# Hybrid decoder trunk: a fifth pair of blocks by seven products, gating values ahead of the attention, four recurrence blocks between its steps

## The chip, the core and the metric

The kernel runs on one core of a Trainium2 chip. The metric is the device time of one execution in microseconds (us), lower is better. All arithmetic is in float32. A matmul of the program shows as two matmul records in the trace, each with its weight load; counts below are counts of records unless they say "of the program".

## The reference

Two layers, a prompt of 1024 rows and 8 single-row samples (1032 columns together, T in the kernel). Per layer:

```
h = RMSNorm_pre(x) * (1 + scale) + shift
P = h @ W_in                       # 3008 columns, split:
#   q_down 384 | kv_down 256 | k_rope 64 | mla_gate 512 | rw_in 896 | rw_gate 256 | gm_u, gm_v, gm_gate 256 each
A = silu(mla_gate) * latent_attention(rms(q_down), ckv, kpe)    # 4 heads, causal softmax over 1024 keys
B = silu(rw_gate)  * rwkv7(rw_in)                               # recurrence: r, k, v, decay, rate
C = silu(gm_gate)  * (gm_u * (Ws @ layernorm(gm_v) + b))        # chunked gating, 128 rows a chunk
x = x + gate * RMSNorm_post(concat(A, B, C) @ W_out)
```

The samples attend over paged caches. New cache rows, states and shifts are outputs too.

## The kernel before

The activations `hT` lie transposed in SBUF: 8 tiles of 128 features by 1032 columns. `W_in` is cut into blocks of 128 output columns (`BLOCKS`, lines 56 to 63), each 128x1024, which SP loads one after another into a ring of four places (`ring`, loop at line 636). The order is q0 to q2, g0 to g3 (the attention's gates), rw0, gv0 and gv1 (the gating values gm_v), rw1 to rw6 (rows of the recurrence), gg, gu, rg.

The first 2\*NPAIR blocks go two at a time through `pair(m)` on TensorE. A pair is 2 weight halves by 2 halves of the 1032 columns, multiplied in the manner of Strassen and Winograd: seven products in place of eight, each in two parts of four matmuls of 258 columns (line 687), into six PSUM banks. VectorE forms the sums of weights (lines 1212 to 1219) and adds the partial results (lines 1226 to 1241); ScalarE copies two of the products (lines 1018 and 1023) and then squares or gates what is done in `after(m)`. The sums of activations T1 to T4 are formed once.

Then come the rotary queries, the heads' queries, the keys and values, and after them one stage in which TensorE, ScalarE and VectorE all follow one list written out by hand, `plan`. Its entries are:

- F: half of the work of a job, 4 matmuls of the program. A job is a third (344 columns) of one of the remaining blocks (line 887), or one 128-row tile of gv0 and gv1 together (256 columns, line 876). E is the copy of a finished job out of PSUM, by ScalarE (line 1072) for recurrence blocks, by VectorE with layer norm statistics (lines 1366 to 1370) for gating values.
- S: scores of two query tiles of one head (lines 904 and 907). MX: mask, maximum and bias on VectorE (lines 1387 to 1391). EX: the exponential on ScalarE (line 1083). NO: division by the sum on VectorE (lines 1395, 1397). T: transposes on TensorE (line 924), copied out of PSUM by ScalarE (line 1093). PV: the weighted values (lines 932, 934), gated on VectorE (line 1404).
- VN: the row normalisation of three tiles of the gating values (line 1378), after which GpSimd applies gain and bias.

There are 16 steps, u = 0 to 15. A step is S(u+1), MX of its two tiles m and m+1, then twice (T, EX and NO of one tile each), then PV(u). In steps 0 to 6 ScalarE does EX(m) ahead of the copy of T(2u), from step 7 on behind it. Score widths are 128 and 256 for u+1 below 4, then 384 and 512, 640 and 768, 896 and 1024. Each step has four slots for F: a before T(2u), b before T(2u+1), c before PV(u), d after it. `share` spreads `left` halves evenly over the 64 slots. `left` is what remains after the four halves fed beside the first scores and with 36 kept for what follows the attention. Before, that is 90 - 4 - 36 = 50.

In the late steps (n of 16 and more) T(2u+1) uses the same PSUM bank as T(2u), and waits for ScalarE's copy of it.

Of the kernel before, what the change touches and what calls it, by code (L numbers as in the profile page):

```python
# [37 lines left out]
KAPPA = float(np.exp(np.float64(-0.5)))  # L38
NEG = -1.0e30
CH = T // 3  # L40
NPAIR = 4
HT, QT = T // 2, T // 4

V_BADA, V_PRE, V_POST, V_QN, V_MU, V_W0, V_A0, V_KK, V_KA, V_RK, V_LG, V_LB, V_W00, V_B0 = (
# [10 lines left out]

BLOCKS = ([(f"q{i}", i * 128, 128) for i in range(3)]
          + [(f"g{i}", 704 + i * 128, 128) for i in range(4)]
          + [(f"rw{i}", 1216 + i * 128, 128) for i in range(1)]
          + [(f"gv{i}", 2624 + i * 128, 128) for i in range(2)]
          + [(f"rw{i}", 1216 + i * 128, 128) for i in range(1, 7)]  # L60
          + [(f"gg{i}", 2880 + i * 128, 128) for i in range(2)]
          + [(f"gu{i}", 2368 + i * 128, 128) for i in range(2)]
          + [(f"rg{i}", 2112 + i * 128, 128) for i in range(2)])
# [39 lines left out]
def bass_hybrid_trunk(nc, a):  # L103
    with ExitStack() as ctx:
# [47 lines left out]
        ring = R1[:, 0:4096].rearrange("p (s k c) -> p s k c", s=4, c=P)  # L152
# [77 lines left out]
        with nc.Fori(0, DEPTH) as layer:  # L230
            lay = bass.ds(layer, 1)

            def dram(name):

                ap = a[name][lay]
                names = " ".join("abcdef"[:len(ap.shape) - 2])
                return ap.rearrange(f"o p {names} -> (o p) {names}")
# [262 lines left out]
            def part(b, hf, s):  # L500
# [9 lines left out]
            smlbank = lambda *n: PB[:, 6 + smlno[n] % 2, :]  # L510

            JOBS = [("gv", 8), ("gvs", 0)] + [("gv", t) for t in range(8)] \
                + [(f"rw{i}", c) for i in range(1, 7) for c in range(3)] \
                + [(n, c) for n in ("gg0", "gg1", "gu0", "gu1", "rg0", "rg1") for c in range(3)]
            jobno = {x: j for j, x in enumerate(JOBS)}
            jobbank = lambda j: PB[:, 6 + (len(sml) + j) % 2, :]
# [32 lines left out]
            plan = []  # L549
# [3 lines left out]
            def feed(n):  # L553
                for _ in range(n):
                    j, hf = halves.pop(0)
                    plan.append(("F", j, hf))
                    if hf:
                        plan.append(("E", j, 0))
                    if hf and JOBS[j + 1:] and JOBS[j + 1][0] == "gvs":
                        plan.extend([("F", j + 1, 0), ("F", j + 1, 1), ("E", j + 1, 0)])  # L560
# [1 line left out]
            def units(w):  # L562
                plan.extend(("U", w, 3 * f + c) for f in range(2) for c in range(3))

            feed(2)
            plan += [("warm", 0, 0), ("S", 0, 0), ("MX", 0, 0), ("MX", 1, 0)]
            feed(2)
            plan += [("EX", 0, 0), ("EX", 1, 0), ("NO", 0, 0), ("NO", 1, 0)]
# [1 line left out]
            for u in range(NU):  # L570
                share = [left * (4 * u + i + 1) // (4 * NU) - left * (4 * u + i) // (4 * NU) for i in range(4)]
                m = 2 * u + 2
                if m < NI:
                    plan += [("S", u + 1, 0), ("MX", m, 0), ("MX", m + 1, 0)]
                for e in range(2):
                    feed(share[e])
                    order = [("EX", m + e, 0), ("T", 2 * u + e, 0)]
                    plan += [x for x in (order if u + 1 < NSM else order[::-1]) if x[0] == "T" or m < NI]
                    if m < NI:
                        plan.append(("NO", m + e, 0))  # L580
                feed(share[2])
                plan.append(("PV", u, 0))
                if 10 <= u < 13:
                    plan.append(("VN", u - 10, 0))
                feed(share[3])
            plan += [("mix", 6, 0), ("mix", 2, 0), ("mix", 3, 0), ("kg", 0, 0), ("kg", 1, 0)]
            feed(6)
# [30 lines left out]
            with nc.Block() as block:  # L618
                @block.sync
                def _(sp):  # L620
# [12 lines left out]
                    for i in range(4, len(BLOCKS)):  # L633
                        name = BLOCKS[i - 4][0]
                        if i < 2 * NPAIR + 4:
                            sp.wait_ge(st_full, 14 * (i // 2 - 1))
# [3 lines left out]
                        if i == 5:  # L640
                            sp.dma_start(a["x_stream"][0, 0:S], a["x_prompt"]).then_inc(s_x0, 16)
                            sp.dma_start(a["x_stream"][0, S:T], a["x_sample"]).then_inc(s_x0, 16)
                        if i == 2 * NPAIR - 1:
                            sp.wait_ge(ckv_fin, 9)
# [4 lines left out]
                            sp.dma_start(a["kpe"][lay, S:T].rearrange("o p c -> (o p) c"), kpeo[0:NS, NT, 0:RP]).then_inc(s_out, 16)  # L649
                        if i == 2 * NPAIR + 3:  # L650
                            sp.dma_start(wuk, dram("w_uk")).then_inc(s_wkv, 16)
# [24 lines left out]
                def _(pe):  # L676
# [94 lines left out]
                    def q_rotary(t):  # L771
                        free_small("qp", t)
                        for k in range(3):
                            mm = pe.matmul(smlbank("qp", t)[0:rows(t), 0:256], qd[:, k, cols(t)], wuq[:, k, 512:768],
                                           start=(k == 0), stop=(k == 2))
                        mm.then_inc(sm_full, 1)
# [8 lines left out]

                    for m in range(NPAIR):
                        pair(m)
# [7 lines left out]
                    q_rotary(0)  # L795
                    pe.wait_ge(st_act, 4 * NPAIR)
                    pe.wait_ge(st_dve, 10 * NPAIR)
                    for t in range(1, 9):
# [63 lines left out]
                    def project(j, hf):  # L862
                        n, c = JOBS[j]
                        if hf == 0:
                            if j < 2:
                                pe.wait_ge(sm_free, len(sml) - 1 + j)
                            else:
                                pe.wait_ge(pj_free[j % 2], j // 2)
                            if c == 0 and n != "gvs":
                                for i in ([blkno["gv0"], blkno["gv1"]] if n == "gv" else [blkno[n]]):  # L870
                                    pe.wait_ge(win_in[i % 4], 16 * (i // 4 + 1))
                        for k in range(4 * hf, 4 * hf + 4):
                            if n == "gv":
                                w2 = ring[:, 0:2, k, :]
                                if c < NT:
                                    mm = pe.matmul(jobbank(j)[:, 0:256].rearrange("p (w c) -> p w c", w=2), hT[:, k, cols(c)], w2,  # L876
                                                   start=(k == 0), stop=(k == KT - 1))
                                else:
                                    g = 32 * (k % 4)
                                    mm = pe.matmul(jobbank(j)[g:g + 32, 0:256].rearrange("p (w c) -> p w c", w=2), hT[:, k, last32], w2,  # L880
                                                   start=(k < 4), stop=(k >= 4), skip_group_check=True)
                            elif n == "gvs":
                                if k == 4:
                                    pe.wait_ge(rows8_done, 3)
                                    mm = pe.matmul(jobbank(j)[0:NS, 0:256], pick8, gv8, start=True, stop=True)
                            else:
                                mm = pe.matmul(jobbank(j)[:, 0:CH], ring[:, blkno[n] % 4, k, :], hT[:, k, chunk(c)],  # L887
                                               start=(k == 0), stop=(k == KT - 1))
                        if hf == 1:
                            mm.then_inc(pj_full, 1)  # L890
                        elif j == len(JOBS) - 1:
                            mm.then_inc(hl_done, 1)
# [114 lines left out]
                def _(act):  # L1007
# [12 lines left out]
                    def whole(m):  # L1020
                        for s in range(2):
                            act.wait_ge(st_full, 14 * m + 5 + s)
                            act.activation(part(2 * m, 0, s), pairbank(0, s), ACT.Identity).then_inc(st_act, 1)

                    def after(m):
                        if m > 3:
                            return
                        act.wait_ge(st_dve, 10 * m + 10)
                        act.drain()
                        for b in (2 * m, 2 * m + 1):  # L1030
                            n = BLOCKS[b][0]
                            f = int(n[-1])
                            if n[0] == "q":
                                act.activation(qsq[:, f, :], qd[:, f, :], ACT.Square)
                                act.activation(qd[:, f, :], qd[:, f, :], ACT.Identity, scale=vec[:, V_QN + f:V_QN + f + 1]).then_inc(qg_done, 1)
                            elif n[0] == "g":
                                act.activation(mixT[:, f, :], mixT[:, f, :], ACT.Silu).then_inc(qg_done, 1)
# [5 lines left out]
                    for m in range(1, NPAIR):  # L1043
# [3 lines left out]
                            act.drain()  # L1047
                            latent_square(8).then_inc(sskv_done, 1)
                        whole(m)
                    after(NPAIR - 1)  # L1050
                    for h in range(H):
                        full(f"qn{h}")
                        act.activation(qT[:, h, :].rearrange("p (c t) -> p c t", c=3), bigbank(f"qn{h}"), ACT.Identity).then_inc(big_free, 1)
# [553 lines left out]
            Lo2, mxo, fw, gl2, w2 = (sm2[:, o:o + 2] for o in (48, 50, 52, 54, 56))  # L1607
            m1, nM, gl, rw, nmb = (sm2[:, o:o + 1] for o in (58, 59, 60, 61, 62))
# [44 lines left out]
            i = ACT_PLAN.index((0, "rw", "X2"))  # L1653
# [809 lines left out]
```

## Time and profile before

| | |
|---|---|
| median of 3 runs | 1921.95 us (1920.18 to 1926.05) |
| profiled execution, own time | 1925.26 us |
| its span, first to last instruction | 1923.3 us |
| busy: TensorE, VectorE, ScalarE, GpSimd | 94%, 50%, 27%, 9% |
| mean granted TensorE clock | 0.991 |
| the attention stage with its fill, layer 1 | 267.24 to 486.99 us from the span's start |
| the same in layer 2 | from 1217.11 us |

Times in the rows are microseconds from the span's start. A timeline row gives start, length, engine, line, operation, output from input, shapes and count; in brackets the idle time of that engine before it and what ended it. Matmul lengths overlap the next one, so the time of a stretch is read from start to start.

### The profile page before, as it was taken

How to read it: one execution, taken by the hardware profiler on the slowest of the kernel's cores; microseconds unless marked ns; L12 is line 12 of the kernel's file. 1: busy time of each engine (PE TensorE's matmuls, PEld its weight loads, DVE VectorE, ACT ScalarE, POOL GpSimd, SP SyncE). 2: the span in 40 equal slices, each digit the busy share in tenths (PEclk: the TensorE clock that was granted, in tenths of full speed). 3: DMA queues.
4: the chain of work that ended last, by engine and by line, in shares of the span. 5: the costliest groups of instructions: out<-in, count | busy, mean ns of one | idle time of the engine just before them, and what ended most of it. 6: DMA issues, size and time to landing. Idle time of an engine off the chain costs nothing. (4 is left out here: it accounts for less than half of the span.)

```text
span 1923.3 us, 46312 instructions
## 1 busy us (share of the span) xinstructions
PE 1808.6 (94%) x19472; PEld 1163.1 (60%) x19472; DVE 963.6 (50%) x2105; ACT 511.2 (27%) x1192; POOL 181.5 (9%) x175
## 2 busy tenths in 40 slices
PE   3999999999998999999969999999999989999998
PEld 2688666656665566654437885666566656666543
DVE  2423544232585877764243243532327767776642
ACT  3111112222322343322221211123225123433221
POOL 0000100002331200000000010000113340000000
PEclk9999999999999999999989999999999999999999
DMA  9231200000114666543160311010001157664440
GB/s 393 107 117 37 72 1 22 23 22 12 37 56 128 204 188 195 174 179 149 60 242 30 132 29 65 1 34 16 18 22 54 29 167 207 186 194 143 182 171 37
DMA packets 105547, 198.71 MB, mean 103 GB/s; under 512 B 17410, under 2 KB 87580, under 8 KB 101620
## 3 DMA queue, kind: packets, MB, share of 16 engines
q1 hardware_dynamic: 105332, 195.67, 30.8%
q8 instruction: 156, 2.56, 0.6%
q14 instruction: 59, 0.48, 0.1%
HBM read 182.81 MB, written 21.26 MB: 106 GB/s over the span
## 5 line engine op out<-in xcount | busy, mean ns | idle before, releaser
L887 PE MATMUL PB<-RB,R 128*128 128x344 f32 x1152 | 351.9, 455 | 0.0
L887 PEld LDWEIGHTS PB<-RB,R 128*128 128x128 f32 x1152 | 211.7, 190 | 110.8 <-issue 14.4
L1835 PE MATMUL PB<-WUQ,Q 32*32 32x256 f32 x5120 | 200.0, 384 | 17.3 <-DVE WUQ L2016 10.5
L2220 PE MATMUL PB<-RB,R 128*128 128x512 f32 x496 | 214.9, 593 | 0.0
L2016 DVE STREAM_TRANSPOSE WUQ<-RB 128x512 f32<-128x512 f32 x316 | 203.0, 680 | 13.7 <-DMA RB<-in_cache 10.2
L2220 PEld LDWEIGHTS PB<-RB,R 128*128 128x128 f32 x496 | 93.9, 190 | 115.9 <-issue 113.8
L1835 PEld LDWEIGHTS PB<-WUQ,Q 32*32 32x32 f32 x5120 | 88.7, 104 | 45.3 <-issue 24.1
L1072 ACT ACTIVATE R<-PB 128x344 f32<-128x344 f32 x60 | 27.5, 458 | 281.3 <-PE PB L887 281.3
L687 PE MATMUL PB<-RB 128*128 128x258 f32 x384 | 87.4, 381 | 0.0
L687 PE MATMUL PB<-RB,R 128*128 128x258 f32 x384 | 86.7, 382 | 0.0
L1387 DVE TENSOR_TENSOR PB<-PB,CST 128x128 f32<-128x128 f32 x64 | 18.8, 294 | 130.9 <-PE PB L907 130.4
L1083 ACT ACTIVATE R<-PB,sm,small 128x128 f32<-128x128 f32 (+3 forms) x64 | 53.3, 833 | 101.1 <-DVE sm L1391 100.4
L687 PEld LDWEIGHTS PB<-RB,R 128*128 128x128 f32 x384 | 72.3, 190 | 12.5 <-issue 2.1
L687 PEld LDWEIGHTS PB<-RB 128*128 128x128 f32 x384 | 72.8, 190 | 10.7
L729 PE MATMUL PB<-R,RB 128*128 128x320 f32 x256 | 71.1, 441 | 1.8 <-PEq L260 1.8
L904 PE MATMUL PB<-RB 128*128 128x128 f32 (+2 forms) x192 | 71.7, 496 | 0.0
L282 PE MATMUL PB<-R,WUQ 128*32 128x512 f32 x144 | 25.7, 699 | 43.9 <-DVE WUQ L334 41.9
L1856 PE MATMUL PB<-RB 128*32 128x256 f32 x1024 | 65.1, 388 | 0.9 <-ACT RB L1961 0.9
L729 PEld LDWEIGHTS PB<-R,RB 128*128 128x128 f32 x256 | 49.4, 194 | 22.7 <-issue 3.2
L876 PE MATMUL PB<-R,RB 128*128 128x256 f32 x256 | 61.0, 383 | 0.0
L2318 POOL TENSOR_TENSOR sm<-sm,small 128x1 f32<-128x1 f32 (+1 forms) x18 | 9.9, 548 | 538.3 <-DVE sm L2350 538.3
L1961 ACT ACTIVATE RB<-PB 64x256 f32<-64x256 f32 x128 | 48.3, 378 | 31.4 <-PE PB L1846 30.3
(394 smaller groups left out, 2783.8 us busy)
## 6 DMA issues: line engine op xcount, KB each, us to landing
RB<-in_cache SPq DMA_DIRECT2D x512, 160.0 KB, 2.6
R<-in_w_in SPq DMA_DIRECT2D x44, 512.0 KB, 3.9
R<-in_w_ada SPq DMA_DIRECT2D x14, 1536.0 KB, 10.8
RB<-in_w_ada SPq DMA_DIRECT2D x6, 1536.0 KB, 16.6
RB<-out_x_stream SPq DMA_DIRECT2D x2, 4096.0 KB
out_x_stream<-RB SPq DMA_DIRECT2D x16, 512.0 KB
RB<-in_x_prompt SPq DMA_DIRECT2D x1, 4096.0 KB
RB<-in_w_out SPq DMA_DIRECT2D x8, 512.0 KB, 3.9
```

Source lines behind the costliest of these rows:

```text
L687: mm = pe.matmul(pairbank(x, s), w[:, k, :], b[:, k, s * QT:(s + 1) * QT], start=(first and k == 0), stop=(k == 3), skip_group_check=True)
L729: mm = pe.matmul(smlbank("kv", t)[:, 0:KVW], hT[:, k, cols(t)], wkv_in[:, k, :], start=(k == 0), stop=(k == KT - 1))
L876: mm = pe.matmul(jobbank(j)[:, 0:256].rearrange("p (w c) -> p w c", w=2), hT[:, k, cols(c)], w2, start=(k == 0), stop=(k == KT - 1))
L887: mm = pe.matmul(jobbank(j)[:, 0:CH], ring[:, blkno[n] % 4, k, :], hT[:, k, chunk(c)], start=(k == 0), stop=(k == KT - 1))
L904: pe.matmul(sbank(2 * u + e)[:, c:c + w], qT[:, h, i * P:(i + 1) * P], kT[:, h, c:c + w], start=True, stop=False)
L1072: act.activation(to, jobbank(j)[:, 0:CH], fn).then_inc(pj_free[j % 2], 1)
L1083: act.activation(pbuf(n), sbank(n), ACT.Exp, bias=nbr[:, n:n + 1], scale=scq[:, i:i + 1], accum_out=Lr[:, n:n + 1]).then_inc(ex_done, 1)
L1835: mm = pe.matmul(PB[qp[o], 2 * (h % 2) + q % 2, 0:256], Q4[qp[q], g, :], k[qp[q], c], start=(g == 0), stop=(g == NB - 1), skip_group_check ...
L1856: mm = pe.matmul(PB[qp[c], 7, f * KVL:(f + 1) * KVL], PT[:, s, 32 * c:32 * c + 32], qpage(q)[:, (4 * s + c) % 8, RP:RP + KVL], start=(h == ...
L1961: op = act.activation(PT[hp[w], :, e * 64:(e + 1) * 64], t4[hp[e], :, w, :], ACT.Identity)
L2016: op = dve.transpose(KTr[:, n % 4], pages[:, :, fcol(rb):fcol(rb) + 32])
L2220: mm = pe.matmul(PB[0:n, 2 * (t % 2) + hf, :], mixT[:, k, cols(t)], wo[:, k, hf * 512:(hf + 1) * 512], start=(k == 0), stop=(k == 5))
```

## The change

Five pairs in place of four: rw1 and rw2 move up in the order and are made by `pair(4)`. The gating values move behind them, to ring places 2 and 3, and all of their jobs are fed ahead of the first scores. VN moves from steps 10 to 12 to steps 1 to 3. Of the recurrence blocks rw3 to rw6 are left for the stage. The number of halves becomes 78, of which 18 are fed before S(0), 2 beside it, 36 are kept, and `left` is 22. `after(3)` now runs inside pair 4; the call behind the loop, which would be `after(4)` and return at once, is gone.

```diff
-NPAIR = 4
+NPAIR = 5
 BLOCKS = ([(f"q{i}", i * 128, 128) for i in range(3)]
           + [(f"g{i}", 704 + i * 128, 128) for i in range(4)]
-          + [(f"rw{i}", 1216 + i * 128, 128) for i in range(1)]
+          + [(f"rw{i}", 1216 + i * 128, 128) for i in range(3)]
           + [(f"gv{i}", 2624 + i * 128, 128) for i in range(2)]
-          + [(f"rw{i}", 1216 + i * 128, 128) for i in range(1, 7)]
+          + [(f"rw{i}", 1216 + i * 128, 128) for i in range(3, 7)]
...
             JOBS = [("gv", 8), ("gvs", 0)] + [("gv", t) for t in range(8)] \
-                + [(f"rw{i}", c) for i in range(1, 7) for c in range(3)] \
+                + [(f"rw{i}", c) for i in range(3, 7) for c in range(3)] \
...
-            feed(2)
+            feed(18)
             plan += [("warm", 0, 0), ("S", 0, 0), ("MX", 0, 0), ("MX", 1, 0)]
             feed(2)
...
-                if 10 <= u < 13:
-                    plan.append(("VN", u - 10, 0))
+                if 1 <= u < 4:
+                    plan.append(("VN", u - 1, 0))
...
                             if n == "gv":
-                                w2 = ring[:, 0:2, k, :]
+                                w2 = ring[:, 2:4, k, :]
...
                         whole(m)
-                    after(NPAIR - 1)
```

## Rows read from the trace of the kernel before

**Rows 1.** The page: busy time by engine, and one costliest group.

```profile
PE 1808.6 (94%) x19472; PEld 1163.1 (60%) x19472; DVE 963.6 (50%) x2105; ACT 511.2 (27%) x1192; POOL 181.5 (9%) x175
L1072 ACT ACTIVATE R<-PB 128x344 f32<-128x344 f32 x60 | 27.5, 458 | 281.3 <-PE PB L887 281.3
```

**Rows 2.** Windows: pair 3; the attention stage; a stretch with the clock down.

```profile
168.00:192.20 24.20, 24.20 (x113) 21.11 (x114) 6.94 (x18) 3.56 (x6) 0.00 (x0) 1.00 0.14 44
267.20:487.00 219.80, 214.84 (x906) 142.15 (x906) 78.70 (x212) 55.80 (x129) 14.20 (x19) 1.00 0.06 17
600.00:620.00 20.00, 16.65 (x486) 9.26 (x474) 14.38 (x32) 5.21 (x13) 4.38 (x4) 0.83 0.62 180
```

**Rows 3.** Timeline: TensorE at the start of pair 3 and behind it.

```profile
167.95 3.73 PE L687 MATMUL PB<-RB,R 128*128 128x258 f32 x16
...
192.39 0.38 PE L758 MATMUL PB<-CST,R 128*128 128x128 f32 x2
```

**Rows 4.** Timeline: TensorE, a half of each kind and what follows.

```profile
278.64 1.89 PE L876 MATMUL PB<-R,RB 128*128 128x256 f32 x8
280.37 0.82 PE L904 MATMUL PB<-RB 128*128 128x128 f32 x4
...
418.04 2.48 PE L887 MATMUL PB<-RB,R 128*128 128x344 f32 x8
420.35 1.88 PE L904 MATMUL PB<-RB 128*128 128x512 f32 x4
```

**Rows 5.** Timeline: VectorE, first and last instruction for a gating value tile.

```profile
284.16 0.42 DVE L1366 COPY WUQ<-PB 128x256 f32<-128x256 f32 x1
...
285.17 0.18 DVE L1370 BATCH_NORM_AGGREGATE small<-small 128x2 f32<-128x6 f32 x1
```

**Rows 6.** Timeline: SP's queue behind the pairs.

```profile
203.01 1.95 SPq L639 DMA_DIRECT2D R<-in_w_in  x4
```

**Rows 7.** Timeline: scores of widths 128 and 256 end, then ScalarE.

```profile
281.75 0.33 PE L924 MATMUL PB<-CST,R 128*128 128x128 f32 x1
...
282.85 0.46 ACT L1083 ACTIVATE R<-PB,sm,small 128x128 f32<-128x128 f32 x1 [5.08 <-DVE sm L1391]
...
283.84 0.57 ACT L1083 ACTIVATE R<-PB,sm,small 128x256 f32<-128x256 f32 x1 [0.28 <-DVE sm L1391]
...
284.40 0.37 ACT L1093 ACTIVATE RB<-PB 128x256 f32<-128x256 f32 x1
```

**Rows 8.** Timeline: a step of widths 384 and 512; a later exponential.

```profile
307.24 1.99 PE L876 MATMUL PB<-R,RB 128*128 128x256 f32 x8
...
308.61 0.67 ACT L1083 ACTIVATE R<-PB,sm,small 128x384 f32<-128x384 f32 x1 [6.56 <-DVE sm L1391]
...
309.62 0.21 DVE L1391 TENSOR_SCALAR sm<-sm,small 128x1 f32<-128x1 f32 x1
...
311.13 0.60 PE L924 MATMUL PB<-CST,R 128*128 128x128 f32 x4
...
312.48 1.56 PE L932 MATMUL PB<-R,RB 128*128 128x256 f32 x6 [0.75 <-ACT R L1093]
...
337.68 0.77 ACT L1083 ACTIVATE R<-PB,sm,small 128x512 f32<-128x512 f32 x1
...
338.44 0.60 ACT L1093 ACTIVATE R<-PB 128x512 f32<-128x512 f32 x1
```

**Rows 9.** Timeline: late steps, with slot b empty, then with slot c empty.

```profile
411.22 0.71 PE L924 MATMUL PB<-CST,R 128*128 128x128 f32 x5
...
412.57 1.10 ACT L1083 ACTIVATE R<-PB,sm,small 128x896 f32<-128x896 f32 x1
412.66 0.84 PE L924 MATMUL PB<-CST,R 128*128 128x128 f32 x6 [0.73 <-ACT RB L1093]
...
431.48 1.04 PE L924 MATMUL PB<-CST,R 128*128 128x128 f32 x8
...
433.32 3.29 PE L932 MATMUL PB<-R,RB 128*128 128x256 f32 x14 [0.80 <-ACT R L1093]
```

## The prediction

> **What bounds the kernel now.** I read the page's busy shares first: TensorE works 94% of the span, VectorE 50%, ScalarE 27% [rows 1]. Then the windows, by stage. In the pairs TensorE has no idle time; in the attention stage it is busy 214.84 of 219.80 us at full granted clock, while VectorE has 78.70 and ScalarE 55.80 [rows 2]. So TensorE sets the time of both stages that the change touches, and any microsecond put on or taken off it there reaches the end: nothing that follows waits for another engine's work started earlier. Third, the timeline of the attention stage, for what the averages hide: where a slot has no fill, TensorE waits, with ScalarE named as the releaser [rows 8, 9]. Layer 2 repeats layer 1 to a few hundredths of a microsecond, so I work out one layer and double it.
>
> **Products.** Pair 3 runs from 167.95 to 192.39, 24.4 us [rows 3], for 112 records (7 products, 2 parts, 4 matmuls of the program). The six jobs of rw1 and rw2 are 12 halves; a half takes 420.35 - 418.04 = 2.31 us [rows 4], together 27.7. The new pair saves 3.3 us a layer on TensorE. Against this stand its own stalls, if any. In pair 3 VectorE works 6.94 us of 24.20 and ScalarE 3.56 [rows 2], and pair 4 adds the same kinds of work behind them; at the seam VectorE has one multiplication of the mask more, under a microsecond, and its first addition for pair 4 is due only after eight parts. I take 0 (bounds 0 and 1). `after(3)` moves into pair 4, where ScalarE is idle; where it stood before it held TensorE up nowhere, so 0.
>
> **Queues.** SP loads rw1 and rw2 when pair 2 is done, a whole pair (24 us) before use. Its waits for the latent rows and rotary keys now stand behind block 9. Before, SP was held there until 203.01, some 11 us behind the pairs, and then sent four loads at once [rows 6]; now this falls into pair 4, so gv0 and gv1 (blocks 10 and 11) come early, and rw3, rw4 and the key weights right behind the pairs. The outputs of latent rows, which VectorE must see gone before it writes values, go earlier relative to that too. No gain from it, since nobody waited. GpSimd's rotary keys and gains have no one waiting until after the attention: 0 (bounds -0.5 and +0.5).
>
> **Gating values ahead.** Their 16 halves of 1.73 us [rows 4] are the same work in another place. Alone, a tile costs TensorE 3.46 us and VectorE 1.19 [rows 5], with two banks, so it goes at TensorE's rate: 0. VectorE reaches the first scores' maxima perhaps 0.2 us late, and two recurrence halves beside them cover 4.6 us where two gating halves covered 3.5. VN moves to steps where VectorE has as much room as it had later (78.70 us of 219.80 over the stage [rows 2]); it can push a step's maxima back by a few tenths at most, and I leave it at 0 (bounds 0 and 1 a layer).
>
> **What is left to cover the attention's waits.** This is the step that decides. Between the scores and PV a step has a chain that does not shrink with the fill. For widths 128 and 256: scores end at 281.75, exponentials start 1.10 and 2.09 later, and the copy of T(2u+1), which ScalarE does behind both, ends 3.02 us after the scores [rows 7]. For 384 and 512: the first exponential starts 1.37 after 307.24, the second could at 2.6 (its bias instruction ends at 309.83), and exponential to end of copy takes 339.04 - 337.68 = 1.36, together 4.0 us [rows 8]. PV waits for this. In the meantime TensorE has its transposes, 0.38 or 0.76 us, and the fill in slots a to c. Before there were mostly two or three halves there. Afterwards 22 halves on 64 slots leave exactly one in a, b or c in each step, as I get by writing the shares out: step 0 c, 1 b, 2 a d, 3 c, 4 b, 5 a d, 6 c, 7 b d, 8 c, 9 b, 10 a d, 11 c, 12 b, 13 a d, 14 c, 15 b d. A half in d stands behind PV and covers nothing, since the next scores wait for exponentials that are done by then.
>
> Early steps (0 to 7): one half and the transposes are 2.7 or 3.1 us, against 3.02 or 4.0 plus 0.05 for the wait. Step 0 loses 0.4, step 3 (small transposes, wide scores) 1.1, steps 6 and 7 0.95 each. Where the half ends a job and stands in b (steps 1 and 4), ScalarE's copy of 0.46 [rows 1] comes ahead of the second exponential: 1.4 and 1.6. Where it stands in a (steps 2 and 5), T(2u) and its copy come late and the second exponential behind them: 1.2 and 1.7. Sum 9.3.
>
> Late steps (8 to 15): with b empty, T(2u+1) starts 1.44 us after T(2u) (412.66 - 411.22) where five transposes take 0.60 and seven 0.77, so 0.84 or 0.67 is lost [rows 9]; a half in c covers the rest. That is steps 8, 11 and 14: 2.35. With c empty, PV starts 1.84 after T(2u+1) (433.32 - 431.48) where the transposes take 0.87, so 0.97 is lost [rows 9]: steps 9, 12, 15: 2.9. With both empty (steps 10 and 13) both are lost, and the copy waits also for the exponential of 0.97 to 1.2 us that now falls between [rows 9]: 1.95 and 2.2. Sum 9.4.
>
> Together 18.7 us a layer. The kernel before, counted in the same way, has one slot empty in most steps and loses at six places of 0.84 to 0.97 and 0.5 at the start: 5.9 (the idle times of the trace, 0.75, 0.73 and 0.80 twice each and 0.42, give 5.0, because a matmul's modelled end hides 0.1 to 0.2). The growth is 12.8. The bounds: no wait at all beyond those of before gives 0 growth; 0.78 us (the mean of the idle times seen) in all 16 steps gives 12.5 - 5.9 = 6.6; the recurrence copies ahead of an exponential in each of the 11 steps that have one give 5 more, 17.8.
>
> **Sum.** -3.3 + 12.8 = +9.5 us a layer, +19 for two. The working is made against the profiled execution, 1925.26 us with a span of 1923.3, so 1944 there; that execution is 3.3 us above the median, and the forecast for the median is 1921.95 + 18.5, 1940 us, since my slot counts ran 0.8 us a layer above the stage's own 219.75 (103.3 us attention work, 27.7 and 83.2 fill, 5.9 lost).
>
> **A rule on the clock.** The row: in the attention stage the granted clock is 1.00, that is 2.4 GHz, with 5 us idle in 220; in 600 to 620, where TensorE had worked 16.65 of 20 us, it was 0.83, so part of that stretch ran at 1.2 GHz [rows 2]. The stage would have some 18 us idle in 179, never over 2 us at once. The Trainium skill, TensorE: Matmul & The Clock Gate, section "A second HAM failure mode: psum-queue depth-cycling", says that a kernel which idles briefly between groups of matmuls as it goes round its PSUM banks can make the clock swing between the two levels, at a price in throughput. By that rule the stage would be slower still; by the row it stays at 1.00.
>
> **Rivals.**
> 1. Cover was never needed: the waits of before are accidents of single slots, and the chain runs ahead. For it: ScalarE is 25% busy in the stage. Against: every step of before without fill in b or c behind it shows the wait. It would give -3.3 a layer or, with a little, -3.0 a layer, 1915 us. It decides if the growth stays under 3.3 us a layer, 0.2 us a step.
> 2. Only the simple wait, 0.78 a step: +3.3 a layer, 1928 us. For it: these are the sizes seen; against: seen with two or three halves in the step.
> 3. ScalarE's order costs more than I count (copies of finished jobs ahead of exponentials in every such step): 5 a layer more, 1950 us.
> 4. The granted clock swings in the attention stage. With 0.83 as in rows 2 over 159 us of TensorE work a layer: +32 a layer, 2005 us. Against: idle pieces of 0.8 us six times in the stage of before did not move it.
>
> **Chances.** Forecast 0.62 (its own range 1933 to 1947), rival 1 0.10, rival 2 0.13, rival 3 0.10, rival 4 0.05. What a measurement can tell from no change is about 0.3%, 6 us: under 1916 is faster, over 1928 slower. Rival 1 is faster in 0.06 and within in 0.04; rival 2 sits on the bound, 0.05 within and 0.08 slower. Faster 0.06, same 0.09, slower 0.85. The range runs from rival 2 to rival 3, 1928 to 1951, and leaves out rivals 1 and 4 and some edges.
>
> **What would show it.** In the profile of the changed kernel: pair 4 takes 24.4 us without idle time; the stretch from S(0) to the last PV takes about 178 us in place of 220, with 27 to 28 us of gating values ahead of it; PV (line 932) shows idle time with ScalarE's line 1093 as releaser in nearly every step, some 12 to 15 us by the records a layer, transposes the rest; the granted clock is 1.00. If the stage takes 165 us or less, the cover argument is wrong; if pair 4 takes over 26, the product argument; if what follows the attention changes length, I have missed a queue.

## The result and the profile after

The changed kernel takes 1943.91 us (median of 4 runs, 1939.92 to 1948.22) where the kernel before takes 1921.12 (4 runs): a ratio of 1.0116 with a 95% interval of 1.0091 to 1.0140. That is slower by 22.8 us; forecast were 1940 us and a chance of 0.85 for slower. Of the executions behind the figures below, one of e1 (4955 us) and one of e7 (2643 us) were far slower than all others and stand in no figure.

First the page of the changed kernel: its span, and busy time, share and instructions of each engine.

```profile
span 1938.0 us, 46416 instructions
PE 1805.2 (93%) x19504; PEld 1169.9 (60%) x19504; DVE 976.3 (50%) x2133; ACT 507.9 (26%) x1188; POOL 181.3 (9%) x175
```

TensorE is busy 3.4 us less than before [rows 1] in a span that is 14.7 us longer: the time came in as waiting. Where it waits, its windows say: pair 4, the gating values ahead of the scores, and the stage from S(0) to the last PV (length, busy us and count of each engine, granted clock, DMA share, GB/s).

```profile
192.60:217.00 24.40, 24.40 (x115) 21.31 (x114) 5.80 (x13) 2.61 (x5) 7.99 (x7) 1.00 0.19 55
291.70:319.40 27.70, 27.70 (x129) 24.39 (x129) 8.27 (x24) 0.00 (x0) 0.00 (x0) 1.00 0.00 1
319.40:497.60 178.20, 162.34 (x682) 99.78 (x681) 70.29 (x188) 52.55 (x123) 14.47 (x19) 1.00 0.05 15
```

Pair 4 and the gating values have no idle time at all; the stage has 15.9 us, where it had 5 in 219.8 [rows 2]. The clock stays at 1.00. The list of groups names the waiting instructions (busy, mean ns, then idle us before them and the releaser, both layers):

```profile
L924 PE MATMUL PB<-CST,R 128*128 128x128 f32 x288 | 42.6, 279 | 7.7 <-ACT R L1092 3.9 <-ACT RB L1092 2.5 <-DVE R L1396 1.1
L932 PE MATMUL PB<-RB 128*128 128x256 f32 x128 | 31.7, 390 | 14.4 <-ACT RB L1092 14.4
L932 PE MATMUL PB<-R,RB 128*128 128x256 f32 x128 | 31.5, 389 | 9.7 <-ACT R L1092 9.6
```

Line 932 is PV, line 1092 ScalarE's copy of the transposes (1093 before): 24.1 us of idle time in place of 6.2. A single step with its half in slot b, number 4, in TensorE's timeline, and ScalarE in the same stretch:

```profile
355.91 0.55 PE L924 MATMUL PB<-CST,R 128*128 128x128 f32 x3
356.30 2.48 PE L887 MATMUL PB<-RB,R 128*128 128x344 f32 x8
358.62 0.60 PE L924 MATMUL PB<-CST,R 128*128 128x128 f32 x4
360.57 1.56 PE L932 MATMUL PB<-R,RB 128*128 128x256 f32 x6 [1.36 <-ACT R L1092]
361.97 0.39 PE L934 MATMUL PB<-R,RB 128*128 128x128 f32 x2
362.19 1.67 PE L904 MATMUL PB<-RB 128*128 128x384 f32 x4
```

```profile
358.81 0.46 ACT L1071 ACTIVATE R<-PB 128x344 f32<-128x344 f32 x1 [0.39 <-PE PB L887]
359.17 0.77 ACT L1082 ACTIVATE R<-PB,sm,small 128x512 f32<-128x512 f32 x1
359.83 0.20 ACT L1082 ACTIVATION_READ_ACCUMULATOR R<-PB,sm,small 128x1 f32 x1
359.92 0.60 ACT L1092 ACTIVATE R<-PB 128x512 f32<-128x512 f32 x1
```

These are the widths of [rows 8]. The half ends, ScalarE copies the finished job, then does the second exponential, then the copy that PV waits for: 1.95 us from the transposes to PV, of which they work 0.44. In [rows 8], where the half before holds a gating job that VectorE copies, ScalarE has one instruction less to do.

TensorE at the last PV of each layer and behind it, and at both ends of the paged and recurrent loop of layer 2:

```profile
497.64 2.77 PE L887 MATMUL PB<-RB,R 128*128 128x344 f32 x9
...
1457.60 12.60 PE L887 MATMUL PB<-RB,R 128*128 128x344 f32 x43
...
1570.19 1.51 PE L1834 MATMUL PB<-WUQ,Q 32*32 32x256 f32 x32 [1.87 <-PEq L618]
...
1814.54 3.68 PE L2219 MATMUL PB<-RB,R 128*128 128x512 f32 x8
```

The same points before are 486.99, 1436.86, 1549.43 and 1799.84. So the change has cost 10.65 us by the end of the first attention (0.13 of them were there before pair 3) and 20.7 by the end of the second. The span shows only 14.7 of it, because the loop of layer 2, which the change doesn't touch, took 244.4 us in this execution and 250.4 in the one before. In the other profiled executions of this study it took 245.4 to 253.4, while what follows it took 123.4 to 123.5 in all of them; what makes it vary was not looked for. The medians, 22.8 apart, agree with the 21.

### The profile page after: what moved, and what is told of

Read it like the earlier page. It is cut to its first block and busy times, and to the rows that moved or that the text cites. A ratio compares the mean times of both kernels' runs of the same rounds, so it can differ in the third digit from the quotient of the medians.

```text
span 1938.0 us, 46416 instructions
## 1 busy us (share of the span) xinstructions
PE 1805.2 (93%) x19504; PEld 1169.9 (60%) x19504; DVE 976.3 (50%) x2133; ACT 507.9 (26%) x1188; POOL 181.3 (9%) x175
## 5 line engine op out<-in xcount | busy, mean ns | idle before, releaser
L887 PE MATMUL PB<-RB,R 128*128 128x344 f32 x960 | 291.5, 455 | 0.0
L887 PEld LDWEIGHTS PB<-RB,R 128*128 128x128 f32 x960 | 177.4, 190 | 91.5 <-issue 9.0
L2015 DVE STREAM_TRANSPOSE WUQ<-RB 128x512 f32<-128x512 f32 x316 | 202.8, 679 | 12.8 <-DMA RB<-in_cache 10.0
L2219 PEld LDWEIGHTS PB<-RB,R 128*128 128x128 f32 x496 | 93.9, 190 | 115.9 <-issue 113.8
L687 PE MATMUL PB<-RB 128*128 128x258 f32 x480 | 109.3, 381 | 0.0
L687 PE MATMUL PB<-RB,R 128*128 128x258 f32 x480 | 108.3, 382 | 0.0
L687 PEld LDWEIGHTS PB<-RB,R 128*128 128x128 f32 x480 | 90.4, 190 | 15.0 <-issue 2.1
L687 PEld LDWEIGHTS PB<-RB 128*128 128x128 f32 x480 | 91.0, 190 | 13.4
L1071 ACT ACTIVATE R<-PB 128x344 f32<-128x344 f32 x48 | 22.0, 459 | 271.8 <-PE PB L887 271.8
L876 PE MATMUL PB<-R,RB 128*128 128x256 f32 x256 | 55.8, 380 | 0.0
## 6 DMA issues: line engine op xcount, KB each, us to landing
R<-in_w_ada SPq DMA_DIRECT2D x14, 1536.0 KB, 10.5
RB<-in_w_ada SPq DMA_DIRECT2D x6, 1536.0 KB, 18.5
```

The lines of the kernel that those rows point to most:

```text
L687: mm = pe.matmul(pairbank(x, s), w[:, k, :], b[:, k, s * QT:(s + 1) * QT], start=(first and k == 0), stop=(k == 3), skip_group_check=True)
L2015: op = dve.transpose(KTr[:, n % 4], pages[:, :, fcol(rb):fcol(rb) + 32])
L2219: mm = pe.matmul(PB[0:n, 2 * (t % 2) + hf, :], mixT[:, k, cols(t)], wo[:, k, hf * 512:(hf + 1) * 512], start=(k == 0), stop=(k == 5))
```

## The experiments

Stage is the time from S(0) to the last PV of layer 1, idle what of it TensorE was not busy, both from the profiled execution. The last column is what the trace gives per layer against the kernel before: stage, plus 27.7 where the 16 halves of gating values stand ahead of it, plus 24.4 for a fifth pair, minus 2.3 where step 15 has no half in slot d (in the others that half runs behind the last PV), less the same for before.

| kernel | stage | idle | granted clock | ratio to before (95%) | per layer, trace |
|---|---|---|---|---|---|
| before | 219.75 | 5.0 | 1.00 | 1 | 0 |
| changed | 178.18 | 15.9 | 1.00 | 1.0116 (1.0091 to 1.0140) | +10.5 |
| e1 five pairs alone | 195.42 | 7.9 | 1.00 | 1.0003 (0.9982 to 1.0024) | 0.0 |
| e2 gating ahead alone | 196.32 | 8.0 | 1.00 | 1.0034 (1.0013 to 1.0056) | +4.3 |
| e3 slots | 170.93 | 8.4 | 1.00 | 1.0000 (0.9982 to 1.0018) | +1.0 |
| e4 PV late | 175.08 | 12.2 | 0.99 | 1.0062 (1.0040 to 1.0084) | +7.4 |
| e5 no fill | 170.49 | 36.8 | 0.86 | one run, 2028.6 us | +51.4 |
| e6 changed, mended | 164.10 | 2.9 | 1.00 | 0.9949 (0.9922 to 0.9976) | -5.9 |
| e7 five pairs, mended | 189.08 | 0.8 | 1.00 | 0.9920 (0.9896 to 0.9943) | -8.6 |
| e8 before, mended | 213.55 | 0.3 | 1.00 | 0.9936 (0.9918 to 0.9953) | -6.2 |
| e9 copy first | 174.25 | 12.7 | 1.00 | 1.0060 (1.0038 to 1.0081) | +6.6 |
| e10 five pairs, copy first | 188.07 | 0.5 | 1.00 | 0.9899 (0.9879 to 0.9918) | -9.6 |

For e5 the 22 halves behind the stage (50.8 us) are added, less the 2.3 of the one that stands there before too.

The last column doesn't see what happens behind the stage. In every kernel a matmul of the recurrence behind the last PV (74 us behind it in the kernel before; line 956, three lines later where PV is late) waits 1.9 us for VectorE. TensorE's timeline and a window behind that wait, first the kernel before, then e3:

```profile
561.02 1.42 PE L956 MATMUL PB<-RB,CST 128*128 128x344 f32 x4 [1.92 <-DVE R L1440]
561.00:564.40 3.40, 3.38 (x12) 2.29 (x13) 3.31 (x4) 0.00 (x0) 3.40 (x2) 1.00 0.06 9
```

```profile
564.22 1.42 PE L956 MATMUL PB<-RB,CST 128*128 128x344 f32 x4 [1.92 <-DVE R L1439]
565.60:569.00 3.40, 3.40 (x8) 1.99 (x7) 3.40 (x2) 0.00 (x0) 3.40 (x2) 0.50 0.43 113
```

In both layers of e3, e7 and e8 and in the second layer of e5, e6 and e10 the clock fell to 1.2 GHz there for some 3.4 us; in all other layers it stayed at 2.4 GHz. The fall costs 1.7 us: from the last PV to the loop e10 takes 110.3 us in layer 1 and 112.0 in layer 2. Counted up to the paged and recurrent loop, the difference per layer is then +2.7 for e3, -6.9 for e7 and -4.5 for e8, and -4.2 and -7.9 in the second layers of e6 and e10. The trace shows one execution of each kernel, so whether this fall comes with the kernel or with the execution isn't shown; in e6, e10 and e5 the two layers of one execution differ.

**e1, five pairs alone.** The changed kernel with the gating values back inside the attention.

```diff
-            feed(18)
+            feed(2)
-                if 1 <= u < 4:
-                    plan.append(("VN", u - 1, 0))
+                if 10 <= u < 13:
+                    plan.append(("VN", u - 10, 0))
```

> Five pairs, but the gating values stay inside the attention: 2 halves before the first scores, 38 (14 of gating values, 24 of recurrence blocks) on the 64 slots, VN in steps 10 to 12. Cover theory (what is lost is TensorE waiting at PV and between transposes where too little fill stands): the pair gives -3.3 us a layer, 2.4 halves a step leave about 9 us of waits a layer against 5.9, so about -0.2 a layer: 1921 us (1917 to 1926). Rival, that the fifth pair itself or its loads and seams cost the time: 1935 us or more, with idle time in the pairs.

Measured 1924.59 us beside 1924.20 of before. The fifth pair costs nothing by itself and gains nothing in sum: 3.3 us are saved and 3 waited away.

**e2, gating values ahead alone.** The kernel before with `feed(18)` in place of `feed(2)` and VN in steps 1 to 3.

> Four pairs as before, but all 18 halves of gating values ahead of the first scores, VN in steps 1 to 3; 34 recurrence halves on the 64 slots. Cover theory: 2.1 halves a step leave some 10 us of waits a layer against 5.9, so +4 a layer: 1930 us (1925 to 1935). Rival, that running the gating values by themselves is what costs (VectorE, banks, VN early beside narrow scores): the whole loss or most of it, 1938 us or more. Rival, no cover needed: 1921.

Measured 1930.55 us beside 1924.20; the stage with its gating values is 4.3 us longer a layer. Neither part brings the loss alone; 0.0 and 4.3 do not add up to 10.5 either. By the count of slots, each part takes fill out of the same slots, and what is left covers less.

**e3, the same fill in other slots.**

```diff
-                share = [left * (4 * u + i + 1) // (4 * NU) - left * (4 * u + i) // (4 * NU) for i in range(4)]
+                share = [0, 1, 1, 0] if u in (2, 5, 7, 10, 13, 15) else [0, 1, 0, 0] if u in (1, 4, 9, 12) else [0, 0, 1, 0]
```

> The changed kernel with the same 22 halves, but none in slots a and d: one half in b or c in each step, both b and c in steps 2, 5, 7, 10, 13 and 15. Same work on every engine. Cover theory: the waits of those six steps go (1.2 + 1.7 + 0.9 + 1.95 + 2.2 + 0.95 = 8.9 us a layer), 1944 - 18 = 1926 us (1922 to 1931). Rival, that it is the amount of fill and not its place, or the engines' own rate: 1944 us.

Measured 1926.15 us beside 1924.20. With the work of every engine unchanged, moving ten halves within their steps (four from slot a to b, six from d to c) takes 9.6 us a layer off the changed kernel's stage, where 8.9 were expected. It is the place of the fill that counts.

**e4, PV behind the next scores in the early steps.**

```diff
                     plan += [("S", u + 1, 0), ("MX", m, 0), ("MX", m + 1, 0)]
+                if 1 <= u < NSM:
+                    plan.append(("PV", u - 1, 0))
...
-                plan.append(("PV", u, 0))
+                if u >= NSM - 1:
+                    plan.append(("PV", u, 0))
```

> The changed kernel with PV(u-1) behind the scores S(u+1) in steps 1 to 7, so that the next scores stand between the transposes and the PV that waits for their copy. Same work on every engine. Cover theory: the waits of steps 0 to 6 (about 8.4 us a layer) nearly go, at most 1 us is left: 1944 - 15 = 1929 us (1925 to 1934). Rival, that VectorE's or ScalarE's rate bounds the early steps: the wait moves to the transposes, 1940 us or more.

Measured 1935.68 us beside 1924.20: better than the changed kernel by 0.5%, not by the 0.8% expected. The waits at PV in steps 0 to 6 went, but two came at the transposes (2.00 and 0.91 us), as the rival had it; the time lies between the two forecasts (1934 at most, 1940 at least). TensorE's timeline in step 3, then windows of the stretch before, the slow half and the stretch behind:

```profile
348.00 0.27 PE L927 MATMUL PB<-CST,R 128*128 128x128 f32 x1
350.27 0.66 PE L927 MATMUL PB<-CST,R 128*128 128x128 f32 x2 [2.00 <-issue]
350.72 3.94 PE L890 MATMUL PB<-RB,R 128*128 128x344 f32 x8
354.50 1.67 PE L907 MATMUL PB<-RB 128*128 128x384 f32 x4
```

```profile
345.00:350.00 5.00, 3.27 (x13) 1.33 (x11) 2.35 (x7) 1.30 (x5) 0.00 (x0) 1.00 0.38 105
350.50:354.50 4.00, 4.00 (x10) 2.52 (x10) 1.85 (x6) 0.63 (x3) 1.60 (x3) 0.60 0.02 6
355.00:360.00 5.00, 5.00 (x21) 2.71 (x21) 2.43 (x8) 1.14 (x3) 4.86 (x8) 1.00 0.00 0
```

The second transposes write the bank from which VectorE gates PV(u-1), and that gating now stands behind both maxima: it ended at 350.16, and the transposes started at 350.27. The profile calls the wait "issue", but the kernel's `turn` waits for that gating before it writes the bank, and the time fits. Then the half that followed took 3.78 us in place of 2.31, at a granted clock of 0.60, so mostly at 1.2 GHz. It is the same in layer 2 (1.99 us of idle time, then 3.95 us for the half).

**e5, no fill beside the steps.** `share = [0, 0, 0, 22 if u == 15 else 0]`.

> The changed kernel with none of the 22 halves beside the 16 steps; they all run behind the last PV. Cover theory: every step then shows its bare chain. PV waits 2.7 us in steps 0 to 2, 3.4 in 3, 3.3 in 4 to 6, 2.4 in 7, 2.2 to 2.7 (with the transposes' 0.84) in 8 to 14, 1.6 in 15: 42 us a layer against 18.7, so from S(0) to the last PV 150 us, and the whole 23 us a layer above the changed kernel: 1989 us (1980 to 1997). Rival, that the waits are accidents of single slots: under 1960. Rival, that longer waits bring the clock down: over 1997, with the granted clock under 1 in the stage.

Measured 2028.6 us (one run, before 1923.64). All sixteen PV wait, 31.6 us in all, and the transposes 5.3, so the chain is about as long as reckoned (42 counted from start to start, where the idle times of the records come out smaller). TensorE in step 1, and the windows of the narrow steps and of the whole stage:

```profile
332.91 1.49 PE L904 MATMUL PB<-RB 128*128 128x128 f32 x4
334.32 1.23 PE L907 MATMUL PB<-RB 64*128 64x128 f32 x4
335.48 0.90 PE L924 MATMUL PB<-CST,R 128*128 128x128 f32 x3
338.56 1.22 PE L932 MATMUL PB<-RB 128*128 128x256 f32 x2 [2.18 <-ACT RB L1092]
339.57 0.64 PE L934 MATMUL PB<-RB 128*128 128x128 f32 x2
340.00 1.49 PE L904 MATMUL PB<-RB 128*128 128x128 f32 x4
```

```profile
320.00:490.00 170.00, 133.15 (x510) 78.60 (x509) 70.39 (x188) 48.46 (x113) 14.36 (x19) 0.86 0.02 7
328.00:355.00 27.00, 16.82 (x48) 9.33 (x48) 14.01 (x50) 6.93 (x24) 0.00 (x0) 0.60 0.00 0
```

The two groups of scores of step 1 take 2.57 us here (332.91 to 335.48); the same two took 1.38 before (280.37 to 281.75) [rows 4, 7]. The clock was down for much of the stage. Beside its two halves (4.6 us) TensorE is busy 129.0 us in it, where in the changed kernel it is busy 109.2 beside 23 halves (53.1): 20 us more for the same work, as much as the stage is longer than the 150 expected. Both layers with their halves make 103 of the 105 us, so the rest of this single run is as in the others. The cover theory had the waits right and the time 40 us too low; the third rival was right as well.

**e6, e7 and e8, the slots mended.** All three have e4's PV and a half in slot b of every step, which covers VectorE's late gating and the bank's copy. Their shares:

```diff
# e6, on the changed kernel
+                share = [0, 1, int(u in (7, 9, 10, 12, 13, 15)), 0]
# e7, on e1
+                share = [0, 1, 1, int(u < 6)]
# e8, on the kernel before
+                share = [int(u < 2), 1, 1, 1]
```

> The changed kernel with PV(u-1) behind S(u+1) in steps 1 to 7, a half in slot b of every step (so VectorE's gating, now late, and the bank's copy are covered) and the other six halves in slot c of steps 7, 9, 10, 12, 13, 15. Cover theory: 3 to 4 us of waits a layer are left, 5 us a layer under the kernel before: 10 us under it, 1912 us where it has 1922 (-0.3% to -0.7%). Rival, that VectorE's order (gating behind both maxima) holds the second transposes: idle time of 1 us and more there in steps 3 to 7, and no gain on the kernel before.

> Five pairs, gating values inside the attention, PV(u-1) behind S(u+1) in steps 1 to 7, and the 38 halves as one in b and one in c of each step and one in d of steps 0 to 5. Cover theory: no wait over 0.5 us is left, so the pair's 3.3 and the 5.9 of waits of the kernel before are both gained, 9 us a layer: 18 under the kernel before, -0.95% (-0.7% to -1.1%). Rival, that the gains don't add (VectorE at the narrow steps): -0.5% or less.

> The kernel before (four pairs) with the same placing: PV(u-1) behind S(u+1) in steps 1 to 7, its 50 halves one each in b, c and d of each step and one in a of steps 0 and 1. Cover theory: its 5 to 5.9 us of waits a layer go: -11 us, -0.55% (-0.35% to -0.65%); against the five pairs of the same call this gives the fifth pair by itself, 6.6 us or 0.35%. Rival, that a pair is worth nothing by itself: both kernels alike.

Measured 1911.03, 1909.42 and 1912.59 us beside 1923.64. All three beat the kernel before, by 0.5, 0.8 and 0.6%, with 2.9, 0.8 and 0.3 us of idle time left in the stage. By the stages e7 is 2.4 us a layer better than e8, the fifth pair's share; the intervals of the two overlap, so the times alone don't show it. The pair was expected to bring 3.3.

**e9 and e10, the copy ahead of the exponential.** One word of the plan, `order[::-1]` in all steps; e9 on the changed kernel, e10 on e1 with e7's shares and PV where it was.

```diff
-                    plan += [x for x in (order if u + 1 < NSM else order[::-1]) if x[0] == "T" or m < NI]
+                    plan += [x for x in order[::-1] if x[0] == "T" or m < NI]
```

> The changed kernel with ScalarE's copy of the transposes ahead of the exponential in steps 0 to 6 too, as it is from step 7 on; nothing else moves. If in the early steps it is the place of the second exponential ahead of the copy that holds PV, the waits of steps 3 and 6 go (slot c filled), those of 1 and 4 fall to 0.8 and 0.9, and those of 2 and 5 (slot a filled) stay: about 3.5 us a layer less, 7 us under the changed kernel, 1937 us where that has 1944. Rival, that the chain from scores to exponentials holds PV whatever ScalarE does first: no difference.

> Five pairs, gating values inside, the 38 halves as in the mended five-pair kernel (b and c in each step, d in steps 0 to 5), PV where it was, and the copy ahead of the exponential in every step. With a half in both b and c the copy of T(2u+1) has 2.3 or 1.7 us before PV: no wait over 0.3 us at PV, 8 to 9 us a layer under the kernel before, -0.9% (-0.65% to -1.1%), like the one with PV moved. Rival, that later exponentials hold the next step's transposes through VectorE's division: idle time ahead of transposes, -0.5% or less.

Measured 1939.44 and 1907.28 us beside 1928.15. e9's stage is 3.9 us shorter than the changed kernel's, as reckoned (3.5). e10 has the lowest ratio of the study, 1.0% under the kernel before (its interval overlaps that of e7); it changes slots and order together against e1, so what each is worth there isn't shown. This is left of the waits:

```profile
L924 PE MATMUL PB<-CST,R 128*128 128x128 f32 x288 | 44.0, 279 | 1.0 <-DVE R L1396 0.8
L932 PE MATMUL PB<-R,RB 128*128 128x256 f32 x128 | 30.2, 379 | 0.0
L932 PE MATMUL PB<-RB 128*128 128x256 f32 x128 | 30.2, 379 | 0.0
```

## Why the prediction was right

- **Products, -3.3 us a layer.** Right. TensorE's timeline of pair 4 in the changed kernel runs from 192.74 to 217.10, 24.4 us [rows 3]:

```profile
192.74 3.65 PE L687 MATMUL PB<-RB,R 128*128 128x258 f32 x16
...
217.10 2.75 PE L774 MATMUL PB<-WUQ,RB 128*128 128x256 f32 x12
```

- **Queues and seams, 0.** Right as far as it can be seen: the stretch from the end of pair 4 to the gating values is 74.6 us (217.10 to 291.73), and from 192.61 before to 267.24 it was 74.6 too.
- **Gating values ahead, 0 in work.** Right, 27.7 us (291.73 to 319.46, TensorE never idle). Their price is that they cover nothing where they stand (e2, +4.3).
- **The waits, +12.8 us a layer.** The mechanism was right, step by step: PV waits 1.3, 1.1, 1.1, 1.5, 1.6, 0.9 and 0.9 us beyond the transposes in steps 1 to 7 (forecast 1.4, 1.2, 1.1, 1.6, 1.7, 0.95, 0.95), and in the late steps some 0.9 and 0.97 where 0.84 and 0.97 were forecast. By the records PV is idle 12.1 us a layer and the transposes 3.9, at the lower edge of the 12 to 15 named. The term was mis-sized by 1.1: the stage shrank by 41.6 where 55.4 of fill left it (27.7 of gating values, 27.7 of recurrence), so 13.9 came in. The waits themselves, counted from start to start, add up to 19.0 where 18.7 were forecast; steps 1 to 7 came out a little shorter, but in step 0 both transposes waited for VectorE's division (0.26 and 0.28 us of idle time), which I had not counted. The other 0.9 is PV's own work, taken as fixed: nine more of the sixteen PVs stand behind a wait, and there each takes 0.10 us longer. The one of [rows 8], like that of step 4 above, takes 1.40 us from its start to its last part; without a wait it takes 1.30 in the kernel before:

```profile
339.88 1.46 PE L932 MATMUL PB<-R,RB 128*128 128x256 f32 x6
341.18 0.38 PE L934 MATMUL PB<-R,RB 128*128 128x128 f32 x2
```

- **The correction from 19 to 18.5** was wrong. It rested on my slot counts running 0.8 above the stage of before; the four terms as written add up to 220.1, 0.35 above. And the last half of step 15 stands behind the last PV, outside the stage, so only 80.9 of the 83.2 us of fill belong in the sum, the attention's own work is 105.3 us and not 103.3, and the surplus was none. Without the correction the forecast would have been 0.5 us nearer.
- **The clock.** No fall in the stage of the changed kernel, as the row of before had it. The longest idle time there is 1.45 us. In e4 and e5, where single waits were 2 us and more, it did fall, so the rival is a real hazard of this plan where waits grow; the stages of the other kernels were free of it. The Trainium skill, TensorE: Matmul & The Clock Gate, section "A second HAM failure mode: psum-queue depth-cycling", which the prediction named for it, says that frequent brief idling between groups of matmuls makes the clock swing. e5 agrees (0.86 over its stage); the changed kernel, with 19 waits of 0.26 us and more and 15.9 us of idle time in 178, doesn't (1.00).
- **The rivals.** That cover was never needed falls with e3, e5 and e9. The simple wait of 0.78 a step (1928 us) and the heavier one (1950) lie on either side; the measured 1944 is within the range and nearer to the forecast than to either. The trace is plainer than the time: 13.9 us of growth a layer, where rival 2 has 6.6 and rival 3 17.8.

That e7's stage is 1.0 us longer than e10's with only 0.3 us more of idle time in it has the same ground: seven PVs stand right behind scores in e7, and each takes 0.10 us longer than behind a half. TensorE in step 4 of e7, then of e10:

```profile
341.50 1.56 PE L935 MATMUL PB<-R,RB 128*128 128x256 f32 x6
342.89 0.38 PE L937 MATMUL PB<-R,RB 128*128 128x128 f32 x2
```

```profile
337.43 1.46 PE L932 MATMUL PB<-R,RB 128*128 128x256 f32 x6
338.72 0.38 PE L934 MATMUL PB<-R,RB 128*128 128x128 f32 x2
```

What stays open: why PV is quicker right behind a half, and what decides whether the clock comes down at a wait.

## What to carry to other kernels

Work that fills another chain's gaps has two values, its own rate and what it covers; before making it cheaper or moving it, write out for each step of the chain what is left to stand in each gap, because an engine that is 94% busy can still have lost more in waits than the cheaper work saves. The place of the fill can matter more than how much of it there is: with the same 22 halves, ten of them moved within their steps gave back 9.6 of the 10.5 us a layer that the change had cost up to the last PV. In an engine's list, the small copy that another engine waits for belongs ahead of the long instruction that nobody needs yet (3.9 us a layer in e9).

## What the runs showed of the hardware

A wait of 2.0 us on TensorE in an otherwise dense stretch (e4) was followed by a fall of the clock to 1.2 GHz (granted clock 0.60 over 4 us), the same in both layers; a half of 8 records took 3.78 us there against 2.31. In the stages of the other kernels apart from e5 waits up to 1.54 us (e1) left it at 1.00. The length of the wait alone doesn't settle it: the wait of 1.9 us at line 956 was followed by a fall in 9 of the 24 layers traced, and in e5 a wait of 3.06 us left the clock at 1.00 (381.20 to 404.80). With a wait of 2.2 to 3.3 us in each of the first steps of e5 it was 0.60 over 27 us. There uncovered waits cost about twice their length: 21 us more idle time than in the changed kernel came with 20 us of slower work.

A PV takes 0.10 us longer from its start to its last part when it stands behind a wait (1.40 us for six records, changed kernel) or right behind scores (1.39, e7) than right behind a half (1.30, before and e10).
